# Sigmoid gates of a merge computed as tanh during attention, with tables loaded and a new order of weight chunks

### Which function is being tuned?

```python
def merge_branches(ya, yb, gate_a, gate_b, w_oa, w_ob, w_o):
    return (jax.nn.sigmoid(gate_a) * (ya @ w_oa) + jax.nn.sigmoid(gate_b) * (yb @ w_ob)) @ w_o

qkv_a, z_a, b_a, a_a, q_b, k_b, v_b, gate_a, gate_b = split_in(h @ w_in)
yb = window_attn(q, k, heads(v_b, HKV_B), kc, vc, sink)
y = merge_branches(ya, yb, gate_a, gate_b, w_oa, w_ob, w_o)
x = x + g1 * y
h = modulate(rmsnorm(x, norm2_g[l]), sh2, sc2)
x = x + g2 * moe(h, w_router, router_bias, w_gate[l], w_up[l], w_down[l])
```

### What does the change do?

The eight (layer 1: four) gate products of the first half of the columns are computed during attention, half a product (four matmuls) per step, in bank 7; the products for attention's output stay in bank 6 alone. The sigmoid is taken as (1 + tanh(x/2))/2: ScalarE writes the tanh, VectorE adds 1 and multiplies in one instruction, and the factor 0.5 goes into the copy after the transposes. Table loads are written by hand: one table for ln and exp, one for silu, one for exp and tanh. Ring slots are given out anew, since the early gates lie in slot 3, and layer 1's modulation chunks 0 and 1 are loaded ahead of the second half of `w_o`.

```diff
-    (0, "m0", 1): 3, (0, "m1", 1): 1, (0, "m2", 1): 0, (0, "o", 0): 2, (0, "o", 1): 3,
-    (1, "mod", 0): 0, (1, "mod", 1): 1, (1, "mod", 2): 0, (1, "mod", 3): 1, (1, "mod", 4): 0, (1, "mod", 5): 1,
-    (1, "mod", 6): 0, (1, "mod", 7): 2, (1, "mod", 8): 1, (1, "mod", 9): 0, (1, "mod", 10): 2, (1, "mod", 11): 1,
+    (0, "m0", 1): 1, (0, "m1", 1): 0, (0, "m2", 1): 2, (0, "o", 0): 3, (1, "mod", 0): 0, (1, "mod", 1): 1, (0, "o", 1): 2,
+    (1, "mod", 2): 0, (1, "mod", 3): 1, (1, "mod", 4): 0, (1, "mod", 5): 1,
+    (1, "mod", 6): 0, (1, "mod", 7): 3, (1, "mod", 8): 1, (1, "mod", 9): 0, (1, "mod", 10): 2, (1, "mod", 11): 1,
     (1, "in", 1): 0, (1, "in", 0): 1, (1, "in", 4): 0, (1, "in", 2): 1,
     (1, "in", 5): 0, (1, "in", 3): 0, (1, "m0", 0): 1, (1, "m1", 0): 0, (1, "m2", 0): 2,
-    (1, "m0", 1): 3, (1, "m1", 1): 1, (1, "m2", 1): 0, (1, "o", 0): 2, (1, "o", 1): 3,
+    (1, "m0", 1): 1, (1, "m1", 1): 0, (1, "m2", 1): 2, (1, "o", 0): 3, (1, "o", 1): 2,
 }
 CAP = (96, 64)
...
+LN_EXP, SILU, EXP_TANH = "natural_log_exp_and_others", "silu_and_others", "exp_and_others"
...
         yaT, ybT = QK[:, 4:8, :], krow
+        early_gates = RING[:, 3, :].rearrange("p (g t n) -> p g t n", g=2, t=NT)
...
         tk = carve(slot45, 0)
-        ga, gb = tk(NT, 512), tk(NT, 512)
+        late_gates = tk(2, NT, 512)
...
+                    if plan[n][1] == ("o", 0):
+                        sp.wait_ge(s["mg_d"], c0["mg_d"] + 2 * len(active(l)))
                     load_chunk(n)
                     if plan[n][1] == ("in", 5):
...
-                    for n in range(8):
+                    for n in range(2, 8):
                         load_chunk(where[(1, ("mod", n))])
 
...
+                if l == 0:
+                    sp.wait_ge(S[1]["modmm"], before[1]["modmm"] + 8)
                 expert_part(0, 0)
...
-                    if m % 2 == 0 and j >= 2:
-                        pe.wait_ge(s["at_y"], c0["at_y"] + j - 1)
+                    if m % 2 == 0 and j:
+                        pe.wait_ge(s["at_y"], c0["at_y"] + j)
                     for q in range(nk):
                         for g in range(GB):
-                            mm = pe.matmul(bank[6 + j % 2][64 * g:64 * g + 64, 256 * (m % 2):256 * (m % 2) + 256],
+                            mm = pe.matmul(bank[6][64 * g:64 * g + 64, 256 * (m % 2):256 * (m % 2) + 256],
                                            arow[:, q, A_V + g * DH:A_V + (g + 1) * DH],
                                            probT[:, m % 2, 2 * g:2 * g + 2, q * P:(q + 1) * P], start=q == 0, stop=q == nk - 1)
                     mm.then_inc(s["at_o"], 1)
+
+                def early_gate(n):
+
+                    i, part = (n - 1) // 2, (n - 1) % 2
+                    g, j = divmod(i, len(active(l)))
+                    if part == 0:
+                        if j == 0:
+                            ring_wait(pe, l, (f"m{g}", 0))
+                        if i:
+                            pe.wait_ge(s["mg_a"], c0["mg_a"] + i)
+                    t, w = active(l)[j], ring(l, (f"m{g}", 0))
+                    for k in range(4 * part, 4 * part + 4):
+                        mm = pe.matmul(bank[7][:, :], HT[:, k, t * P:(t + 1) * P], w[:, k, :], start=k == 0, stop=k == KD - 1)
+                    if part:
+                        mm.then_inc(s["mg_mm"], 1)
 
                 pe.wait_ge(s["sc_st"], c0["sc_st"] + 8)
...
                         mm.then_inc(s["at_s"], 1)
+                    if 1 <= n <= len(pairs):
+                        early_gate(n)
...
+                pe.wait_ge(s["mg_a"], c0["mg_a"] + 2 * len(act_t))
                 for t in act_t:
...
-                n = 0
+                n = 2 * len(act_t)
                 for half in range(2):
-                    for step in range(4):
+                    for step in range(0 if half else 2, 4):
                         key = (f"m{min(step, 2)}", half)
                         ring_wait(pe, l, key)
                         w = ring(l, key)
...
+                    if i == 1:
+                        decays(l, s, c0)
+                        act.preload_act_table_set(SILU)
                     if i:
                         silu(l, i - 1)
-                    if i == 1:
-                        decays(l, s, c0)
                     if i == 4:
+                        act.preload_act_table_set(LN_EXP)
                         act.wait_ge(s["gpre_z"], c0["gpre_z"] + 1)
                         act.activation(eg[:, :, :], gcum[:, :, :], ACT.Exp)
                         act.activation(egt[:, :, :], gtot[:, :, :], ACT.Exp)
                         act.activation(ek[:, :, :], ek[:, :, :], ACT.Exp).then_inc(s["gpre_e"], 1)
+                        act.preload_act_table_set(SILU)
                     if i == 5:
                         squares(l, 0)
                     if i == 6:
+                        act.preload_act_table_set(LN_EXP)
...
                         squares(l, 2)
+                act.preload_act_table_set(LN_EXP)
                 l2_scale(l, 2)
                 squares(l, 4)
 
...
                         j, t, h, keys, _ = pairs[n]
...
+                    if n >= 2 and n % 2 == 0:
+                        i = n // 2 - 1
+                        g, j = divmod(i, len(act_t))
+                        act.wait_ge(s["mg_mm"], c0["mg_mm"] + i + 1)
+                        act.activation(early_gates[:, g, j, :], bank[7][:, :], ACT.Tanh, scale=0.5).then_inc(s["mg_a"], 1)
                     if n >= 2:
...
-                for half in range(2):
-                    for step, dst in enumerate((ga, gb)):
-                        for j in range(nact):
-                            n = (4 * half + step) * nact + j
-                            act.wait_ge(s["mg_mm"], c0["mg_mm"] + n + 1)
-                            if half:
-                                act.wait_ge(s["mg_d"], c0["mg_d"] + step * nact + j + 1)
-                            act.activation(dst[:, j, :], bank[n % 8][:, :], ACT.Exp, scale=-1.0).then_inc(s["mg_a"], 1)
-
+                for step in range(2):
+                    for j in range(nact):
+                        n = (4 + step) * nact + j
+                        act.wait_ge(s["mg_mm"], c0["mg_mm"] + n + 1)
+                        act.activation(late_gates[:, step, j, :], bank[n % 8][:, :], ACT.Tanh, scale=0.5).then_inc(s["mg_a"], 1)
+
+                act.preload_act_table_set(LN_EXP)
                 for j, t in enumerate(act_t):
                     act.wait_ge(s["y_ev"], c0["y_ev"] + len(act_t) + j + 1)
                     link(act.activation(h2sq, X[:, t, :], ACT.Square, accum_out=ss[:, j:j + 1]))
                 act.activation(rt[0][:, 0:nn, :], bank[2][:, 0:nn * NE].rearrange("p (t e) -> p t e", e=NE), ACT.Exp,
                                scale=-1.0).then_inc(s["r_a"], 1)
 
+                act.preload_act_table_set(SILU)
                 act.wait_ge(s["routed"], c0["routed"] + 1)
                 act.wait_ge(y_zeroed, 16)
                 C = CAP[l]
...
+                    act.preload_act_table_set(LN_EXP)
                     act.wait_ge(s["comb"], c0["comb"] + 2)
...
-                    for step, x in enumerate((ga, gb)):
-                        for j in range(nact):
-                            dve.wait_ge(s["mg_a"], c0["mg_a"] + (2 * half + step) * nact + j + 1)
-                            link(dve.tensor_scalar(x[:, j, :], x[:, j, :], 1.0, None, ALU.add))
-                            link(dve.reciprocal(x[:, j, :], x[:, j, :]))
-                    for step, x in enumerate((ga, gb)):
+                    gates = (early_gates, late_gates)[half]
+                    dve.wait_ge(s["mg_a"], c0["mg_a"] + 2 * (half + 1) * nact)
+                    for step in range(2):
                         for j, t in enumerate(act_t):
-                            n = (4 * half + 2 + step) * nact + j
+                            n, x = (4 * half + 2 + step) * nact + j, gates[:, step, j, :]
                             m = mrow[:, t, half * 512:(half + 1) * 512]
                             dve.wait_ge(s["mg_mm"], c0["mg_mm"] + n + 1)
                             if step == 0:
-                                dve.tensor_tensor(m, bank[n % 8][:, :], x[:, j, :], ALU.mult).then_inc(s["mg_d"], 1)
+                                dve.scalar_tensor_tensor(out=m, in0=x, scalar=1.0, in1=bank[n % 8][:, :],
+                                                         op0=ALU.add, op1=ALU.mult).then_inc(s["mg_d"], 1)
                             else:
-                                link(dve.tensor_tensor(pa[:, j % 2, :], bank[n % 8][:, :], x[:, j, :], ALU.mult))
+                                link(dve.scalar_tensor_tensor(out=pa[:, j % 2, :], in0=x, scalar=1.0, in1=bank[n % 8][:, :],
+                                                              op0=ALU.add, op1=ALU.mult))
                                 dve.tensor_tensor(m, m, pa[:, j % 2, :], ALU.add).then_inc(s["mg_d"], 1)
                 for j, t in enumerate(act_t):
```

(12 more changed lines are left out.)

### What does the profiler show before the change?

One profiled execution on the slowest core, in us unless ns is written; L12 is line 12 of the kernel. 1 busy time (PEld: TensorE's weight loads), 2 busy tenths in 40 slices (PEclk: granted clock), 3 DMA queues, 4 the chain that ended last, 5 costly groups with the idle time before them and its releaser, 6 DMA issues.

```text
span 1908.8 us, 23929 instructions
## 1 busy us (share of the span) xinstructions
PE 1559.7 (82%) x9857; PEld 907.1 (48%) x9857; DVE 723.2 (38%) x1356; ACT 331.6 (17%) x674; POOL 176.5 (9%) x170
## 2 busy tenths in 40 slices
PE   3999898778999985999999629896868984987781
PEld 1335558634444333655656315544844433544441
DVE  2434675863444144000010054477684424100002
ACT  2244211351000010100010023620042010000001
POOL 1003200230000001000000010310021000000000
PEclk8999999879999986999999859997989995989986
DMA  9641224300330796999999531232131427999993
GB/s 341 260 175 40 83 62 149 89 1 0 110 109 26 272 355 257 343 379 398 378 381 392 184 134 45 73 94 85 49 89 67 132 77 292 377 402 392 385 399 138
DMA packets 117666, 382.39 MB, mean 200 GB/s; under 512 B 37839, under 2 KB 42087, under 8 KB 102711
## 3 DMA queue, kind: packets, MB, share of 16 engines
q1 hardware_dynamic: 101318, 343.92, 48.7%
q0 software_dynamic: 7440, 24.88, 4.1%
q10 hardware_dynamic: 8800, 12.07, 1.7%
HBM read 355.59 MB, written 25.23 MB: 200 GB/s over the span
## 4 chain that ended last, share of the span: by engine, by line
PE 61%; DMA 15%; DVE 13%; ACT 4%; SPq 4%; issue 3%; POOL 0%; ACTq 0%; DVEq 0%; POOLq 0%
PE bank L1152 13%; PE bank L1251 10%; DMA RING<-in_w_up 8%; PE bank L878 6%; PE bank L965 6%; PE bank L1175 4%; PE bank L1260 4%; PE bank L1272 3%; PE bank L817 2%; SPq L524 2%; PE bank L902 2%; PE bank L1298 2%; DMA RING<-in_w_down 1%; PE bank L1083 1%; DVE RING L1901 1%
## 5 line engine op out<-in xcount | busy, mean ns | idle before, releaser
L1251 PE MATMUL bank<-RING,WORK 128*64 128x256 f32 x2176 | 268.8, 404 | 49.0 <-DMA RING<-in_w_up 35.7
L1251 PEld LDWEIGHTS bank<-RING,WORK 128*64 128x64 f32 x2176 | 170.1, 146 | 147.7 <-issue 88.0
L878 PE MATMUL bank<-HT,RING 128*128 128x512 f32 (+1 forms) x384 | 163.9, 583 | 4.9 <-DVE HT L1737 3.3
L1152 PE MATMUL bank<-RING,HT 128*128 128x512 f32 x384 | 165.7, 593 | 1.7 <-DVE WORK L2108 1.7
L2297 DVE TENSOR_TENSOR WORK<-bank,WORK 128x384 f32<-128x384 f32 (+1 forms) x32 | 15.7, 491 | 333.1 <-PE bank L1272 168.2
L1260 PE MATMUL bank<-RING,WORK 128*64 128x512 f32 x544 | 124.2, 598 | 4.7 <-ACT WORK L1597 2.9
L878 PEld LDWEIGHTS bank<-HT,RING 128*128 128x128 f32 x384 | 75.0, 199 | 88.6 <-issue 83.1
L1152 PEld LDWEIGHTS bank<-RING,HT 128*128 128x128 f32 x384 | 72.8, 190 | 93.1 <-issue 90.9
L817 PE MATMUL bank<-RING,HT 128*128 128x496 f32 (+3 forms) x320 | 114.2, 514 | 3.0 <-DMA RING<-in_w_in 3.0
L817 PEld LDWEIGHTS bank<-RING,HT 128*128 128x128 f32 x320 | 61.6, 194 | 53.0 <-issue 44.8
L1175 PE MATMUL bank<-RING,HT 128*128 128x512 f32 x192 | 84.8, 597 | 1.3 <-DVE HT L2130 1.3
(11 more groups left out here) (335 smaller groups left out, 1865.1 us busy)
## 6 DMA issues: line engine op xcount, KB each, us to landing
RING<-in_w_gate SPq DMA_DIRECT2D x34, 2048.0 KB, 12.2
RING<-in_w_up SPq DMA_DIRECT2D x34, 2048.0 KB, 14.2
RING<-in_w_down SPq DMA_DIRECT2D x34, 2048.0 KB, 12.8
RING<-in_w_mod SPq DMA_DIRECT2D x24, 2048.0 KB, 8.5
RING<-in_w_in SPq DMA_DIRECT2D x18, 2048.0 KB, 8.5
expert_rows<-WORK ACTq DMA_DIRECT2D x68, 128.0 KB, 7.0
RING<-in_w_o SPq DMA_DIRECT2D x4, 2048.0 KB, 7.9
low_rows<-RING SPq DMA_DIRECT2D x16, 256.0 KB, 2.1
```

What stands on the lines that cost most here:

```text
L878: mm = pe.matmul(bank[i % 2][:, n], w[:, k, (c % 4) * P:(c % 4 + 1) * P], HT[:, k, n], start=k == 0, stop=k == KD - 1)
L1152: mm = pe.matmul(bank[n % 8][:, :], lhs[:, k, t * P:(t + 1) * P], w[:, k0 + k, :], start=k == 0, stop=k == nk - 1)
L1251: mm = pe.matmul(bk[64 * q:64 * q + 64, 0:256], xT[:, u, k * c:k * c + 64], w[:, k, 256 * q:256 * q + 256], start=k == 0, stop=k == KD - 1)
```

### What were the times without the change?

| | before |
|---|---|
| time, median of 3 (lowest to highest) | 1906.65 us (1906.5 to 1911.39) |
| profiled execution, its own time | 1910.75 us |
| its span | 1908.8 us |
| TensorE busy | 1559.7 us (82%) |
| VectorE busy | 723.2 us (38%) |
| ScalarE busy | 331.6 us (17%) |
| DMA, mean over the span | 200 GB/s |
| mean granted TensorE clock | 0.904 |

### Faster or slower?

Faster: a run takes 3.9% less time than it did.

The changed kernel takes 1832.57 us (median of 4, 1828.61 to 1835.63) against 1906.58 us for the kernel before in the same comparison (median of 4, 1900.3 to 1911.39): a ratio of 0.9612, 95% interval 0.9575 to 0.9650, so 74 us or 3.9% less. The forecast range, 1836 to 1872 us, was missed by 3.4 us, as the kernel took less than its lower end.

A forecast was written before the change was run, and what follows sets the result against it. TensorE was taken to bound the merge, and the round through VectorE, ScalarE and GpSimd attention; gains of 24 + 18 + 2.7 + 7.8 + 2, near 54 us, gave 1853 us, range 1836 to 1872.

The forecast's parts named there:

- the growth of layer 0's attention: Layer 0's attention, taking in 55 us of gate products, grows by 31 us, at least 27.4 unless its own matmuls speed up.
- the table loads in the projections: Around the projections' silu, table loads taken off the path add some 2 us of gain.
- the move of the early gate products into attention: Gate products leave the merge for attention's idle TensorE time: 24 us gained in layer 0, 18 in layer 1.
- The forecast of 18: Layer 1: 27.5 us leave the merge, attention has some 14 idle us plus a slow start; 18 us gained.
- The tables: Table loads: 7.8 us gained at three norms and some 2 us around the projections' silu.
- The norms: Layer 0's second norm, layer 1's first norm and the final norm each lose 2.6 us with one table loaded ahead.
- The modulation wait: Before layer 0's `w_o` product, a 7.38 us DMA wait goes; some 4.7 us hidden under it remain, 2.7 gained.
- VectorE's reciprocals: In the gates' sigmoid, VectorE's reciprocals had slack, so dropping them gives nothing.
- Layer 1's second norm: At layer 1's second norm, the weight transfers behind it take the table-load gain back.
- The rival of the forecast: Half products delay attention's transposes, growth takes all 82.5 us, two more modulation waits: 1911 us; chance of slower 0.03.

### Why was the prediction right in direction and too small in size?

The forecast was 54 us less, at 1853 us, and 74 us were measured. The mechanism was named rightly: attention leaves TensorE idle, the merge is bound by it alone, and products moved from one to the other fill idle time. Two terms of the sum were mis-sized, the growth of layer 0's attention (31 us put down, 17.7 measured) and the table loads in the projections (2 us put down, and 7 us more measured for a part of them put at nothing); the others came within about 2 us, some of them by luck.

**The main cause of the measured gain** is the move of the early gate products into attention. With these products put back into the merge, and all else of the change kept, the kernel took 1891.11 us against 1832.57: 58.5 us. The forecast had 42 us for it (24 in layer 0, 18 in layer 1). The step that failed was the growth of layer 0's attention. 31 us were put down for it, at least 27.4 of them by counting idle time alone; that a busier TensorE gets a higher clock was said in words and given no number. By the traces attention grew by 17.7 us, from 93.86 to 111.58. The term left without a number measured 14.8 us: attention's own matmuls took 62.1 us before and 47.3 us after, where the moved ones are counted at 0.43 us a record. The idle time was 31.8 us and not 27.6, as the stretch read for the forecast left out attention's first 8 us, and 9.3 us of it stayed idle, where the forecast had some 3.6. Against the kernel that differs in nothing but the weave, of the 55.0 us moved 23.6 went into idle time, 11.1 us were given back by attention's own matmuls, which took 58.4 us at a mean granted clock of 0.78 and take 47.3 us at 0.97, and the other 20.3 us are growth. Hand-loaded tables shorten attention by some 3 us (93.86 to 90.72 us with them alone), which makes the 17.7 against the kernel before. In layer 1 the merge lost 25.8 us and attention grew by 5.6: 20.1 us net. The forecast of 18 comes near it partly by luck, since it had 27.5 us out of the merge and 9.5 us of growth.

That it is the filling which raises the clock was shown by itself: with the same 82.5 us of matmuls added to attention of the kernel before, and nothing removed, the kernel took only 22 us more (interval 16 to 28), and attention's own matmuls in layer 0 went from 62.1 to 45 us while the mean granted clock went from 0.73 to 0.98 of full speed (2.4 GHz; the other level is 1.2 GHz). The Trainium skill, "TensorE: Matmul & The Clock Gate", section "HAM oscillation — how this bites in real kernels", tells of matmuls that run at the lower clock since waits between them let it fall; this trace agrees, with its 0.73 in a loop that left a third of the time idle.

**The tables** were put at 7.8 us for three norms and "some 2 us" around the projections. With the hand-written loads alone the kernel took 1888.83 us against 1905.64: 17 us, interval 10 to 21. The norms held: a second norm in layer 0 gave 2.5 us, the final norm 2.6 and layer 1's first 2.3. The failed term is the front. The forecast counted the loads around silu there and put the loads of ln and exp in the norm of q and k at nothing, without a reason. In layer 0 these were on the path from about 128 to 164 us. The wait for the next chunk of `w_in` began at 176.2 us before, at 166.2 with tables alone and at 168.0 with the whole change; counted from the product that runs at 120 us, the stretch to this wait got 7.0 us shorter in both. The chain of waits for that stretch has these loads, and it runs over ScalarE although TensorE is busy there for 52.25 of 56 us. In layer 1 the same loads gave some 1.3 us (the lead of the changed kernel goes from 50.0 us at 1183.65 us of the kernel before to 51.4 at 1196.91).

**The modulation wait** of 7.38 us: 2.7 us forecast, 2.1 us in the trace of the changed kernel, and that they are close is luck. The forecast took what stands behind the wait, 4.7 us, from layer 1, which has two tiles. In layer 0, with four, VectorE's last products and the transposes take 7.1 us, so the modulation product starts 7.1 us after the merge and not 7.5 us: 0.4 us. The other 1.7 us are this product's own time, 1.92 us at a granted clock of 1.00 and not 3.62 us at 0.53, and the kernel with the tables alone had these 1.92 us too, though it kept a wait of 7.41 us. With the new order alone the kernel took 1908.34 us against 1905.64 (interval 0.9 us less to 5 us more), so as a part of the total it is nothing that these runs can show.

**VectorE's reciprocals** were given nothing, and this held: the kernel that has tanh, tables and the new order, with the gates still in the merge, took 1891.11 us, no less than tables alone with 1888.83, although VectorE is busy 633.3 us in it and 724.1 us with tables alone.

**Layer 1's second norm** was said to give nothing because of the weight transfers behind it. In the trace the norm gave its 2.5 us (the lead rose from 71.7 us at the product with `w_o` to 74.3 at the router), and 3 us were lost before the gather, nearly all in the router's products, whose 32 records took 6.65 us where they had taken 3.87; so the lead stood at 71.1 us when the experts began. That is ahead of the first wait for weights, and behind the transfers the lead was 72.5 us. What was forecast came out by luck: the gain was gone before the transfers, and whether they would have taken it is not shown.

The rival of the forecast, that each half product delays the transposes and attention grows by all that is moved, has a small true part. The changed kernel's chain in layer 0's attention shows it (start us, duration us, what):

```profile
401.04 0.49 ACT RING L1531
401.53 0.14 issue
401.67 3.67 PE bank L1105 x8
405.34 0.44 PE bank L1143 x4
405.78 1.06 PE bank L1131 x4
406.84 3.63 PE bank L1105 x8
```

L1531 is the tanh that empties bank 7, L1105 the gate product. Every second half product has to wait for the tanh of the one before, as there is one bank, and that tanh stands behind the exponentials. With the same matmuls but no tanh and no such wait, attention took 106.04 us where it takes 111.58 in the changed kernel, 5.5 us less. Of these 5.5 us, 3.5 are TensorE's waits for this tanh in layer 0's attention, five of them, the longest 1.9 us (engine and line, releaser: us in total, times, longest):

```profile
PE bank L1105 <- ACT RING L1531: 3.5, 5, 1.9
```

The rest is mostly that TensorE is busy 102.28 and not 100.07 us for the same 424 records, at 0.97 and not 0.98. A second bank for the gates was not tried.

By parts that were run alone the sum closes: 58.5 us for the weave and 17 for the tables make 75.5, or 73 with the 2.7 us that the order alone was longer, and 74 were measured.

### What carries over to other kernels?

Work moved from a stage that TensorE fills into one that leaves it waiting pays off twice: by the idle time, and by the higher clock for the work that is there already. So price it with two rows, the stretch's idle time and its granted clock. At a mean clock c, an estimate of what the own matmuls give back is the part (1 - c) of their busy time. For layer 0's 62.06 us at 0.73 that is 16.8 us, and with the added matmuls 17 were found (20, if the added ones are counted at 3.63 us for eight). For layer 1's 34.52 us at 0.85 it is 5.2 us, and 7.1 were found. So the estimate is no upper bound, and the part beyond it is not explained by the clock. A table load on ScalarE counts only where the chain of waits runs over ScalarE, and a stage in which TensorE is busy nine tenths of the time can still have it there.

### What did the runs show of the hardware?

The same few small matmuls ran at either level of the clock from kernel to kernel. What follows layer 0's router products, in the kernel before and then in the changed one (busy time by stretch):

```profile
722.12:732.92 10.80, 8.55 (x60) 4.38 (x58) 9.00 (x39) 0.22 (x1) 1.79 (x4) 0.83 0.43 152
```

```profile
670.76:684.38 13.62, 11.39 (x60) 7.23 (x60) 8.99 (x39) 1.51 (x2) 2.23 (x4) 0.64 0.56 209
```

Two records of one small product in the chains of both, the kernel before and then the changed one:

```profile
730.19 0.22 PE bank L1214 x2
```

```profile
679.25 0.43 PE bank L1238 x2
```

VectorE's work is the same, 9.0 us, and TensorE's 60 records take 11.39 us at 0.64 where they took 8.55 us at 0.83; the stretch is 2.8 us longer, which is what the changed kernel loses again between the router and the gather. Nothing in the change touches these instructions. The groups of the 96 matmuls of the router's logits, both layers (busy us, mean ns, idle before), in the changed kernel and in the one with matmuls added to attention:

```profile
L1225 PE MATMUL bank<-WORK 128*128 128x16 f32 x96 | 14.3, 297 | 0.0
```

```profile
L1212 PE MATMUL bank<-WORK 128*128 128x16 f32 x96 | 16.7, 324 | 0.0
```

In the kernel before they take 11.5 us, and so they do with the chunk order alone; in all three kernels with hand-loaded tables they take 14.3. So this burst of small matmuls after a wait cost up to 45% more in kernels that do not differ in it. What decides between the two levels there is not shown. In the executions of the kernel before the mean granted clock went from 0.905 in the longest (1913.19 us) to 0.912 in the shortest (1900.08 us), with 0.915 as the highest in one of 1905.64 us, so some of their spread of 13 us goes with the clock; what sets it from one execution to the next is open.
